# Router of a mixture of experts: norm sums on VectorE, a turned logits product, and the first round's tokens listed ahead of the sort

**Profile.** One profiled execution on the slowest core, in us unless ns is written; L12 is line 12 of the kernel. 1 busy time (PEld: TensorE's weight loads), 2 busy tenths in 40 slices (PEclk: granted clock), 3 DMA queues, 4 the chain that ended last, 5 costly groups with the idle time before them and its releaser, 6 DMA issues.

```text
span 1766.2 us, 22612 instructions
## 1 busy us (share of the span) xinstructions
PE 1503.6 (85%) x9877; PEld 788.9 (45%) x9877; DVE 645.3 (37%) x1055; ACT 326.4 (18%) x516; POOL 74.5 (4%) x201
## 2 busy tenths in 40 slices
PE   5999999858877976999996699987569679999964
PEld 2445555447664453333332345663434533333323
DVE  1124342257763143222221535535741432222224
ACT  2121211233331020111110212213110201111103
POOL 7000000000000000000001000000000000000020
PEclk9999999969998977999998699978779679999986
DMA  9687561030000086999976410210000869999761
GB/s 335 206 275 246 190 216 51 11 134 3 3 28 24 0 333 238 417 376 357 424 278 264 179 48 25 90 53 0 1 1 0 332 251 426 371 367 423 278 259 65
DMA packets 91264, 334.71 MB, mean 190 GB/s; under 512 B 6441, under 2 KB 37405, under 8 KB 74781
## 3 DMA queue, kind: packets, MB, share of 16 engines
q1 hardware_dynamic: 76160, 285.32, 42.3%
q10 hardware_dynamic: 8956, 25.91, 3.7%
q0 software_dynamic: 6048, 22.02, 3.3%
HBM read 310.17 MB, written 23.07 MB: 189 GB/s over the span
## 4 chain that ended last, share of the span: by engine, by line
PE 74%; DVE 15%; ACT 5%; DMA 4%; issue 2%; POOL 0%; POOLq 0%; SPq 0%; DVEq 0%; ACTq 0%
PE banks L1556 18%; PE banks L1168 15%; PE banks L1578 9%; PE banks L1498 7%; DVE work L1673 4%; PE banks L1201 3%; PE banks L1157 3%; PE banks L1110 3%; PE banks L1138 2%; DMA work<-in_w_down_dram 2%; PE banks L1539 2%; DVE work L1679 2%; DVE ring L1673 1%; DVE x_features L1679 1%; DMA ring<-in_w_ada_dram 1%
## 5 line engine op out<-in xcount | busy, mean ns | idle before, releaser
L1168 PE MATMUL banks<-h_features,ring 128*128 128x512 f32 (+1 forms) x656 | 293.8, 603 | 4.7 <-ACT h_features L837 4.7
L1556 PE MATMUL banks<-ring,work 128*64 128x512 f32 x672 | 231.0, 606 | 2.2 <-ACT work L1023 2.2
L1556 PE MATMUL banks<-work 128*64 128x512 f32 x512 | 212.3, 595 | 0.0
L1168 PEld LDWEIGHTS banks<-h_features,ring 128*128 128x128 f32 (+1 forms) x656 | 122.6, 191 | 159.3 <-issue 155.6
L1673 DVE TENSOR_TENSOR work<-work,banks 128x256 f32<-128x256 f32 (+1 forms) x86 | 43.7, 531 | 259.4 <-PE banks L1556 205.8
L1498 PE MATMUL banks<-y_features,ring 128*128 128x512 f32 x256 | 115.2, 614 | 8.6 <-DVE small L2154 8.6
L1578 PE MATMUL banks<-work 128*64 128x512 f32 x320 | 112.7, 593 | 0.0
L1673 DVE TENSOR_TENSOR work<-work 128x512 f32<-128x512 f32 (+10 forms) x205 | 103.3, 504 | 14.4 <-ACT work L988 3.6
L1556 PEld LDWEIGHTS banks<-ring,work 128*64 128x64 f32 x672 | 70.4, 139 | 79.5 <-issue 74.8
L1578 PE MATMUL banks<-ring,work 128*64 128x512 f32 x256 | 98.4, 592 | 0.0
L1676 DVE TENSOR_SCALAR work<-work 128x512 f32<-128x512 f32 (+5 forms) x54 | 21.4, 396 | 190.8 <-ACT work L1028 124.2
(11 more groups left out here) (334 smaller groups left out, 1913.9 us busy)
## 6 DMA issues: line engine op xcount, KB each, us to landing
ring<-in_w_up_dram SPq DMA_DIRECT2D x16, 2048.0 KB, 12.7
y_features<-in_w_ada_dram SPq DMA_DIRECT2D x28, 1024.0 KB, 5.8
work<-in_w_down_dram SPq DMA_DIRECT2D x14, 2048.0 KB, 14.7
ring<-in_w_gate_dram SPq DMA_DIRECT2D x12, 2048.0 KB, 8.8
work<-in_w_up_dram SPq DMA_DIRECT2D x10, 2048.0 KB, 13.4
work<-in_w_gate_dram SPq DMA_DIRECT2D x10, 2048.0 KB, 12.5
ring<-in_w_ada_dram SPq DMA_DIRECT2D x8, 2048.0 KB, 12.3
h_features<-in_w_gate_dram SPq DMA_DIRECT2D x8, 2048.0 KB, 8.8
```

The costliest lines, as they stand in the source:

```text
L1168: ins = mm(PS[0:w, b, :], lhsT=W[:, k, c0:c0 + w], rhs=h[:, k, :], start=(k == 0), stop=(k == KD - 1))
L1556: ins = mm(PS[rows, bank, :], lhsT=xt[:, k, rows], rhs=ws[lane][:, k, :], start=(k == 0), stop=(k == KD - 1))
```

**Old kernel.**

| what | value |
|---|---|
| median of three runs | 1764.68 us |
| the profiled execution's own time | 1767.98 us |
| its span in the trace | 1766.2 us |
| busy PE / DVE / ACT | 85% / 37% / 18% of the span |
| granted TensorE clock, mean | 0.907 |
| chain that ended last, PE's share | 74% |
| chain that ended last, DVE's share | 15% |
| norm's products (L1138) on the chain, first and second layer | 6.88 us, 6.88 us |
| logits products (L1508) on the chain after the last feature, first and second layer | 10.86 us, 10.87 us |
| first gather's DMA on the chain, first and second layer | 4.42 us, 4.59 us |

**Task.**

```python
x = x + g_m * (jnp.concatenate([y_first, y_second], axis=-1) @ w_out[l])
h = rms_norm(x, norm_gain[l, 1]) * (1.0 + sc_f) + sh_f
x = x + g_f * grouped_moe(h, w_router, router_bias, w_gate[l], w_up[l], w_down[l])
...
def grouped_moe(h, w_router, router_bias, w_gate, w_up, w_down):
    hf = h.reshape(t, d)
    scores = jax.nn.sigmoid((hf @ w_router).astype(jnp.float32))      # 512 x 16
    # best group of 4 experts, then the top 2 experts in it; weights from unbiased scores
    ...
    # tokens sorted by expert into blocks; each block runs one SwiGLU expert
    (jax.nn.silu(xblk @ w_gate[e]) * (xblk @ w_up[e])) @ w_down[e]
    out = jnp.zeros((t, d), h.dtype).at[buf_tok].add(yb * buf_w[:, None])
```

**Change tried.** Five edits, the same in both layers:

- The squares of the second norm of a layer are added up on VectorE while the output projection still runs; TensorE then does one product with the ones instead of eight.
- The logits are computed with the router's weights as the held operand and the 512 tokens moving (8 products of 512 columns, output 16 x 512) instead of with the features held (32 products of 16 columns). The exponential is taken on 16 x 512, and four small transposes bring it to tokens on partitions. They run after the first tile of rows has been transposed.
- The rows are stored in DRAM by one DMA for each of the four tiles, as soon as the tile is copied, instead of one DMA for all.
- The 128 tokens of the first round (the first 64 of expert 0 and of expert 1) are listed directly from the ranks by four small products. The first gather waits only for that list and for the stored rows.
- The lists of the other blocks are computed on TensorE between the gate and the up product of round 0. The rows of round 1 are turned after round 0's up product instead of before it. The engines read the number of passes later. Three buffers change places so that these things can overlap; the renamed semaphores change nothing else.

```diff
@@ ACT, experts @@
-                act.wait_ge(sem("logits_ready"), l + 1)
-                act.activation(sc, PS[:, 4, 0:NT * E].rearrange("p (a b) -> p a b", b=E), ACT.Exp, scale=-1.0)\
-                   .then_inc(sem("logits_exp"), 1)
+                act.wait_ge(sem("logits_ready"), 2 * l + 1)
+                act.activation(sgt[0:E, :], PS[0:E, 4, :], ACT.Exp, scale=-1.0).then_inc(sem("logits_exp"), 1)
...
-                act.wait_ge(sem("rows_copied"), NT * (l + 1))
-                row_dma = sem(f"l{l}_rows_stored")
-                act.dma_start(h_dram.rearrange("(a p) d -> p a d", p=P),
-                              y_[:, :].rearrange("p (a d) -> p a d", d=D)).then_inc(row_dma, 16)
+                    act.wait_ge(sem("rows_copied"), NT * l + t + 1)
+                    act.dma_start(h_dram[t * P:(t + 1) * P, :], y_[:, t * D:(t + 1) * D]).then_inc(row_dma, 16)
@@ POOL @@
-                pool.wait_ge(sem("table_ready"), l + 1)
-                pool.wait_ge(sem(f"l{l}_rows_stored"), 16)
-                passes = passes_of(pool, l)
+                pool.wait_ge(sem(f"l{l}_rows_stored"), 16 * NT)
+                pool.wait_ge(sem("first_rows_known"), l + 1)
...
                 for r in range(ROUNDS + 1):
+                    if r == 1:
+                        pool.wait_ge(sem("rows_known"), l + 1)
@@ PE, norm @@
+                if n in (1, 3):
+                    pe.wait_ge(sem("squares_summed"), (KD - 1) * (n // 2 + 1))
+                    mm(PS[:, 6, :], lhsT=ones, rhs=h[:, 0, :], start=True, stop=True).then_inc(sem("ms_ready"), 1)
+                    return
@@ PE, experts @@
-                for t in range(NT):
-                    for k in range(KD):
-                        if t == 0:
-                            pe.wait_ge(sem("h_ready"), KD * (2 * l + 1) + k + 1)
-                        ins = mm(PS[:, 4, t * E:(t + 1) * E], lhsT=h[:, k, t * P:(t + 1) * P], rhs=wr[:, k, :],
-                                 start=(k == 0), stop=(k == KD - 1))
+                for k in range(KD):
+                    pe.wait_ge(sem("h_ready"), KD * (2 * l + 1) + k + 1)
+                    ins = mm(PS[0:E, 4, :], lhsT=wr[:, k, :], rhs=h[:, k, :], start=(k == 0), stop=(k == KD - 1))
                 ins.then_inc(sem("logits_ready"), 1)
...
+                    if t == 0:
+
+                        pe.wait_ge(sem("logits_exp"), l + 1)
+                        for s in range(NT):
+                            ins = tr(PS[:, 7, s * E:(s + 1) * E], sgt[0:E, s * P:(s + 1) * P], ident[0:E, 0:E])
+                        ins.then_inc(sem("logits_ready"), 1)
...
+                pe.wait_ge(sem("choices_ready"), 3 * l + 2)
+                for t in range(NT):
+                    ins = mm(PS[:, 7, 0:1], lhsT=ohf[:, 2 * t:2 * t + 2, :].rearrange("p a b -> p (a b)"),
+                             rhs=tokid[:, t:t + 1], start=(t == 0), stop=(t == NT - 1))
                 ins.then_inc(sem("rank_ready"), 1)
+
+                def tokens_of_blocks():
+
+                    pe.wait_ge(sem("choices_ready"), 3 * l + 3)
...
-                    turn_x((r + 1) % 2, 16 * ((r + 1) // 2 + 1))
+                        turn_x((r + 1) % 2, 16 * ((r + 1) // 2 + 1))
+                    else:
+                        tokens_of_blocks()
                     lanes_up(1, weights(1, r), xTb[r % 2], range(KD)).then_inc(sem(f"l{l}_up_done"), 1)
+                    if r == 0:
+                        turn_x(1, 16)
@@ DVE, outproj and choose @@
+                    dve.wait_ge(sem("sq_ready"), KD * (2 * l + 1) + k + 1)
+                    signal(tt(h[:, 0, :], h[:, 0, :], h[:, k, :], ALU.add), "squares_summed")
...
                 link(tt(rank, PS[:, 5, 0:NT * E].rearrange("p (a b) -> p a b", b=E), both, ALU.subtract))
+                link(stt(rank_first, both[:, :, 0:2], -1024.0, rank[:, :, 0:2], ALU.mult, ALU.add))
+                signal(stt(ohf, bc(iota128[:, 0:HALF_ROWS], 2 * NT, 1), -1024.0,
+                           rank_first.rearrange("p a b -> p (a b)").unsqueeze(2).to_broadcast([P, 2 * NT, HALF_ROWS]),
+                           ALU.add, ALU.is_equal), "choices_ready")
...
                 link(dve.tensor_reduce(pos, cmp16, AX_X, ALU.add))
+                dve.wait_ge(sem("rank_ready"), 3 * l + 2)
+                signal(dve.tensor_copy(idx_tok[:, 0:1], PS[:, 7, 0:1]), "first_rows_known")
...
-                link(dve.tensor_copy(table[:, 32 + l:33 + l], tabf[:, 32:33]))
+                signal(dve.tensor_copy(table[:, 32 + l:33 + l], tabf[:, 32:33]), "table_ready")
...
-                dve.wait_ge(sem("rank_ready"), 2 * l + 2)
-                signal(dve.tensor_copy(idx_tok[:, 0:MAX_BLOCKS], PS[:, 6, 0:MAX_BLOCKS]), "table_ready")
+                dve.wait_ge(sem("rank_ready"), 3 * l + 3)
+                signal(dve.tensor_copy(idx_tok[:, 1:MAX_BLOCKS], PS[:, 6, 1:MAX_BLOCKS]), "rows_known")
```

More of the change, by code:

```diff
@@ L264, in trunk @@
         xg = mo(2, D)
-        scratch_at = mo_at[0]
-        xTb = [mo(8, P) for _ in range(2)]
+        xT_even = mo(8, P)
         sgt = mo(FE)
+        while_sorting = mo_at[0]
+        xTb = [xT_even, mo(8, P)]
         actb = mo(FE)
@@ L323, in trunk @@
         tabf = ro(64)
-        before, _ = zone(work, scratch_at, mo_at[0])
+        rank_first = ro(NT, 2)
+        before, _ = zone(work, while_sorting, mo_at[0])
         ohb = before(2 * NT, 2, MAX_BLOCKS)
@@ L331, in trunk @@
         picked = before(2, NT * E)
+        ohf = before(2 * NT, HALF_ROWS)
         la, la_at = zone(work, KEEP, 20992)
@@ L621, in _ @@
                     if earlier is None and home == 7:
-                        sp.wait_ge(sem(f"l{l}_rows_stored"), 16)
+                        sp.wait_ge(sem(f"l{l}_rows_stored"), 16 * NT)
                     if earlier is not None:
@@ L740, in _ @@
                     gather(r % 2, idx_tok[:, r:r + 1])
+                passes = passes_of(pool, l)
                 with pool.Fori(0, passes) as it:
@@ L748, in _ @@
                     gather((ROUNDS + 1) % 2, idx_cur[:, 0:1])
-                pool.wait_ge(sem(f"l{l}_rows_stored"), (passes + (ROUNDS + 1)) * 16)
+                pool.wait_ge(sem(f"l{l}_rows_stored"), (passes + (ROUNDS + NT)) * 16)
                 pool.sem_inc(sem("passed"), 1)
@@ L1006, in experts @@
             def experts(l):
-                act.wait_ge(sem("logits_ready"), l + 1)
-                act.activation(sc, PS[:, 4, 0:NT * E].rearrange("p (a b) -> p a b", b=E), ACT.Exp, scale=-1.0)\
-                   .then_inc(sem("logits_exp"), 1)
+                act.wait_ge(sem("logits_ready"), 2 * l + 1)
+                act.activation(sgt[0:E, :], PS[0:E, 4, :], ACT.Exp, scale=-1.0).then_inc(sem("logits_exp"), 1)
+                row_dma = sem(f"l{l}_rows_stored")
                 for t in range(NT):
@@ L1031, in y_out @@
                     act.wait_ge(sem(f"l{l}_down_done"), r + 1)
-                    act.wait_ge(row_dma, (r + 1) * 16)
+                    act.wait_ge(row_dma, (r + NT) * 16)
                     act.activation(yb, PS[:, 5:7, :].rearrange("p a b -> p (a b)"), ACT.Copy)\
@@ L1037, in y_out @@
                     act.dma_start(rows, yb).then_inc(row_dma, 16)
-                act.wait_ge(sem("table_ready"), l + 1)
-                passes = passes_of(act, l)
                 x_copy(0, 0)
@@ L1050, in experts @@
                 y_out(ROUNDS - 1, y_dram[(ROUNDS - 1) * P:ROUNDS * P, :])
+                act.wait_ge(sem("table_ready"), l + 1)
+                passes = passes_of(act, l)
                 with act.Fori(0, passes) as it:
@@ L1457, in ssd @@
                     ins = tr(PS[:, 4, t * P:(t + 1) * P], Bf[:, t * P:(t + 1) * P], ident)
-                ins.then_inc(sem("xs_turned"), 1)
+                ins.then_inc(sem("turns"), 1)
                 pe.wait_ge(sem("ssd_inputs"), 1)
                 mm(PS[:, 5, 0:32], lhsT=upper, rhs=da.rearrange("p a b -> p (a b)"), start=True, stop=True)\
-                    .then_inc(sem("xs_turned"), 1)
+                    .then_inc(sem("turns"), 1)
                 pe.wait_ge(sem("ssd_inputs"), 2)
@@ L1481, in ssd @@
                                      rhs=xdd2[t % 2][:, 256 * g:256 * g + 256], start=True, stop=True)
-                        ins.then_inc(sem("ssd_st_ps"), 1)
+                        ins.then_inc(sem("st_ps"), 1)
                 for j in range(4):
@@ L1516, in experts @@
                     ins.then_inc(sem("rows_turned"), 1)
-                pe.wait_ge(sem("choices_ready"), 2 * l + 1)
+                    if t == 0:
[3 more added lines that the diff above has]
+                        ins.then_inc(sem("logits_ready"), 1)
+                pe.wait_ge(sem("choices_ready"), 3 * l + 1)
                 for t in range(NT):
@@ L1525, in experts @@
                 ins.then_inc(sem("rank_ready"), 1)
[L1527 to L1531, removed]
-                ins.then_inc(sem("rank_ready"), 1)
-                pe.wait_ge(sem("table_ready"), l + 1)
-                passes = passes_of(pe, l)
```

(37 more changed lines are left out.)

**Estimate beforehand.** A chain of short dependent steps from the output projection's end to the first gate product, nothing saturated, was taken to set the end. Keeping 14 of 22 us per layer: 2 x 14 = 28 us, 1764.7 - 28 = 1737 us, range 1727 to 1750.

**Outcome.** New time over old: 0.9955, so close to no change.

Over 20 runs of each, the changed kernel takes 1762.33 us (median) and the kernel before 1769.93 us. The ratio is 0.9955, with a 95% interval of 0.994 to 0.9969: 8 us faster, where 28 were forecast. The span of the changed kernel's trace is 1758.1 us, against 1766.2 before.

A forecast was written before the change was run, and what follows sets the result against it.

The forecast's parts named there:

- its 14 us: Gain expected to remain at round 1 in each layer, out of 22 us at the first gate product.
- not 22: First gate product of round 0: forecast to start about 22 us earlier in each layer.
- nothing is saturated where the change acts: Output projection's end to first gate product: a chain of short dependent steps, all of it setting the kernel's end.
- Norm: Second norm: eight products, 6.88 us, become one; some 3.3 us follow the last projection product; 3.6 us saved.
- Logits: Router: of 10.86 us of products after the last feature, only the last pair, 0.9 us, is left; 8 us saved.
- List: From ranks to token list: 15.2 us become about 3 us for the first round; first gather up to 12 us earlier.
- the stores would run beside the first weights and hold the gather back some microseconds: Row stores, 6.6 us alone, run beside the first weights and may delay the first gather some microseconds.
- 8 of 22 us are given back: Before round 1: second gather starts after the gate product, takes 6 to 8 us; turning and copying, 2 to 3 us, exposed.
- No wait for weights in round 1: Round 1: its weights are asked for earlier too, so no wait for them is expected.
- The way to a slower kernel: Stores and both early gathers queue behind weight loads over 15 us each, stalling round 1: about 1775 us; slower: chance 0.02.

**Why the prediction was wrong.**

The change makes the kernel faster, as forecast, but of 28 us 8 came. The main cause of the measured outcome is the second gather, the one that fetches round 1's rows. The change advances the first gate product by 16.4 us in the first layer (14.6 in the second), but the list for the other blocks is now made behind that product, so the second gather is issued no earlier than before: 56.3 us after the end of the output projection against 55.9 in the first layer, 57.6 against 54.6 in the second. It is also issued behind three weight loads of 2 MB, two of them still in flight, and took 10.98 us, during which TensorE ran out of work for 4.68 us and fell to the lower clock. With these loads held until it had landed, it took at most 4.3 us, and the kernel's ratio to before went from 0.9955 to 0.9858, a gain of 25 us where the forecast had 28. The same hold in the kernel before gave 0.9993, nothing, since the second gather went out ahead of the loads there. With the early first gather taken out and norm and router left in, the ratio was 0.9939: the early gather, the largest saving of the forecast, gave nothing, and the 8 us are those of the norm and the router.

By the forecast's own terms 8.2 of its 14 us are missing in the first layer. 5.6 us of them were missing already at the first gate product, which came 16.4 us earlier and not 22, and 2.6 us more were given back behind it than forecast (9.2, 7.4 and 1.9 us in the second layer). The forecast also set out from the reading that nothing is saturated where the change acts. That was wrong: in the kernel before, the DMA engines' share during the logits products was 0.99, at 419 GB/s, for the weight loads, and the change issues the row stores while such loads still run.

Point by point:

- **Norm: one product instead of eight saves 3.6 us.** Right: 3.4 us (the norm's last product ended 6.9 us after the projection before, 3.5 us after the change).
- **Logits: of eight turned products only the last, 0.9 us, is left after the last feature; 8 us saved.** This step failed: 5.4 us came (8.8 us at the experts' choices, less 3.4), and 4.4 us of products were left after the last feature. TensorE came out of two waits at a granted clock of 0.54, that is mostly at 1.2 GHz, so that the products fell behind the features and took 9.23 us. With extra products in the waits the clock stayed at 1.00 and they took 7.04 us; even then 2.2 us were left, since a product takes 0.86 us and a feature comes every 0.72. The rank products behind them, for which the forecast had no term, lost another 1.7 us of lead: they ran at a granted clock of 0.52, against 0.75 before.
- **List: the first round's tokens are known up to 12 us earlier.** 12 us came at the list itself (7.1 us ahead at the ranks, 19.0 at the list), but the first gather then waited for the row stores: issued 16.4 us earlier, not 22. That the stores would run beside the first weights and hold the gather back some microseconds was said; the last of them took 15.58 us, where the single store before took 6.6, and from list to gather 4.2 us passed, where before it was 1.6. With two of six weight loads held, the stores' median went from 12.7 to 6.2 us and the first gather 3.3 us forward.
- **8 of 22 us are given back, because the second gather ends with the up product after 6 to 8 us.** This step failed too: 10.6 of 16.4 us were given back in the first layer and 9.9 of 14.6 in the second. The gather took 11 us, which left TensorE idle for 4.7 us, and after that idle time the first part of round 1's gate product took 7.2 us at the lower clock instead of 4.5. The forecast counted no clock there at all, though the row of round 0's gate product before (9.10 us for 32 instructions that take 6.9 us in the rounds) shows what it costs.
- **No wait for weights in round 1.** Right, and it held even when, with the loads held for the second gather, round 1's up weights were asked for 13 us later (61.3 instead of 48.4 us after the projection's end).
- **The way to a slower kernel: stores and gathers queue behind weight loads for over 15 us each.** The stores and the second gather did run beside weight loads, and the last store took 9 us longer than the 6.6 us of the single store before, the gather 7 us longer than the 4.3 us with the loads held; that was enough to take most of the gain.

On the two hardware effects the Trainium skill and the traces agree. "DMA: Bandwidth & Descriptors", section "Issuing engines are not separate DMA queues", says that DMAs started by different engines run on the same 16 DMA engines and interleave. Here a store of 512 KB from ScalarE's queue took 12.7 us (median) with six loads of SyncE's issued ahead of it and 6.2 us with four, and a gather from GpSimd's took 11 us with two loads in flight at its issue and at most 4.3 us with none. "TensorE: Matmul & The Clock Gate", section "Loop structure matters more than you think", gives a long wait for a DMA between products as what makes TensorE go cold. Behind the wait of 4.68 us for the second gather the granted clock was 0.50.

**What to carry to other kernels.**

- A pipeline that is started earlier is only as early as its second item. Follow the second gather, load or list through the new order too: if it is made behind the first item's work, the gain of the early start is a loan. Here the early first gather gave nothing alone, and about 7 us a layer once the second gather was no longer slow.
- A small transfer that TensorE waits for must be issued ahead of the bulk loads that are not yet urgent, or these must be held for it: one wait was worth 1% of the kernel's time here (0.9955 to 0.9858).
- When a chain of short steps with idle TensorE is shortened, price its products at the granted clock that holds behind such waits, not at the clock of the rounds.

**What the runs showed of the hardware.**

- Products whose results nobody reads made the kernel faster: with 23 of them in each layer's waits the ratio to before went from 0.9955 to 0.9873; the logits products behind them were granted 1.00 instead of 0.54 and took 7.04 us instead of 9.23. With 44 of them, which overfilled the waits, it was 0.9954, no gain.
- Four row stores of 512 KB issued behind six weight loads: 12.7 us (median) to landing; behind four: 6.2 us. In the kernel before, one store of 2 MB took 6.6 us; it was issued at 651.16 us, some 30 us behind the loads.
- The clock fell although TensorE had not been idle for long at a stretch: two waits of 2.37 and 3.15 us with one product between, and the next 4.9 us were granted 0.54.
